# Attention logits by two stacked products instead of three, with value-tile chunks between the indexer's heads

## The edit

The high and the low part of a query head now stand one above the other on the 128 partitions (64 each), and the key part is repeated in both halves, so one matmul against the keys' high part gives high by high and low by high, and a second against the keys' low part gives the rest (and low by low). The masks go. To get to this layout, the split parts are written into a buffer `tw`, and for every rotated tile but the indexer's key SyncE issues eight transfers within SBUF of 32 partitions each (a query tile 590 KB in all, a key tile 1.7 MB); the indexer's key is the same in both halves and needs none. TensorE waits for the transfers instead of the split. The indexer's heads of one query tile alternate with chunks of the next value tile. SyncE now follows the common schedule, with the weight loads and the transfers in one order; the store of the prompt's values moves from GpSimd's queue to ScalarE's.

```diff
-    for t in (4, 3, 2, 0, 1):
-        s += [("v", t, KC // 2 if t == 3 else 0, KC)]
-        if t == 4:
-            s += [("vpart", 3, 0, KC // 2)]
-        if t != 1:
-            s += [("idx", t, h) for h in range(IH)] + [("idxmask", t)]
+    s += [("v", 4, 0, KC)]
+    for t, following in ((4, 3), (3, 2), (2, 0), (0, 1)):
+        s += [("vpart", following, 0, 2)]
+        for h in range(IH):
+            s += [("idx", t, h)]
+            if h < KC - 3:
+                s += [("vpart", following, h + 2, h + 3)]
+            elif h == KC - 3:
+                s += [("v", following, KC - 1, KC)]
+        s += [("idxmask", t)]
         topk(2)
+    topk(2)
...
+            def spread(c):
+
+                name, r = CH[c], ROPE_AT[CH[c]]
+                sp.wait_ge(rope_hi, r + 1)
+                sp.wait_ge(rope_lo, r + 1)
+                rope_dst_free(sp, name)
+                for x in range(2):
+                    for m in range(2):
+                        own = slice(64 * x + 32 * m, 64 * x + 32 * m + 32)
+                        for y in range(2):
+                            to = slice(64 * x + 32 * y, 64 * x + 32 * y + 32)
+                            if name in KT_AT:
+                                dst, src = kz_of(name)[to, :, m, :], tw[own, r % 2, :, :]
+                            else:
+                                dst, src = q_of(name)[to, m, :], tw[own, r % 2, y ^ m, PAST:KEYS]
+                            sp.dma_start(dst.bitcast(F32), src.bitcast(F32)).then_inc(spread_in[r % 2], 16)
...
-            for c in range(RAW, C_OUT + 10):
+            def further(c):
+
                 load(c)
...
+            for c in range(RAW, 2 * RAW):
+                further(c)
+            for s in SCHED:
+                if s[0] == "end":
+                    further(s[1] + 2 * RAW)
+                elif s[0] == "split":
+                    r = ROPE_AT[CH[s[1]]]
+                    if r:
+                        spread(s[1])
+                    if r + 2 < len(ROPES) and ROPES[r + 2] in KT_AT:
+                        load_keys(ROPES[r + 2])
+            for c in range(AT[("wo", 0)] + 2 * RAW, C_OUT + 10):
+                further(c)
...
-                    dst = kz_of(name)
-                    for m in range(2):
-                        ins = act.activation(dst[:, 0, m, :], ro[:, r % 2, :], ACT.Copy, scale=hmask[:, m:m + 1])
-                    ins.then_inc(rope_hi, 1)
+                    dst = (tw[:, r % 2, :, :] if r else ki[:, :, :])[:, 0, :]
+                    act.activation(dst, ro[:, r % 2, :], ACT.Copy).then_inc(rope_hi, 1)
...
-                    dst = kz_of(name)
-                    for m in range(2):
-                        ins = v.scalar_tensor_tensor(out=dst[:, 1, m, :], in0=ro[:, r % 2, :], scalar=hmask[:, m:m + 1],
-                                                     in1=dst[:, 0, m, :].bitcast(F32), op0=ALU.mult, op1=ALU.subtract)
-                    ins.then_inc(rope_lo, 1)
+                    dst = tw[:, r % 2, :, :] if r else ki[:, :, :]
+                    v.tensor_tensor(dst[:, 1, :], ro[:, r % 2, :], dst[:, 0, :].bitcast(F32), ALU.subtract).then_inc(rope_lo, 1)
...
                     if ix == 0:
-                        pe.wait_ge(rope_lo, N_KI)
+                        pe.wait_ge(rope_lo, 1)
+                        for r in range(N_KI - 2, N_KI):
+                            wait_spread(pe, r)
...
-                    pe.wait_ge(rope_lo, last_rope(g) + 1)
+                    if t == 4:
+                        wait_spread(pe, last_rope(g))
+                        wait_spread(pe, ROPE_AT[("kb", g) if diff else ("ka", 0)])
...
-def logits(pe, dst, qh, ql, kt, m, t):
+def logits(pe, dst, q, kt, t):
 
     n = NMOV[t]
-    q, k = slice(QCOL[t], QCOL[t] + P), slice(KCOL[t], KCOL[t] + n)
-    pe.matmul(dst, qh[:, q], kt[:, 0, m, k], start=True, stop=False)
-    pe.matmul(dst, ql[:, q], kt[:, 0, m, k], start=False, stop=False)
-    return pe.matmul(dst, qh[:, q], kt[:, 1, m, k], start=False, stop=True)
+    cols, keys = slice(QCOL[t], QCOL[t] + P), slice(KCOL[t], KCOL[t] + n)
+    pe.matmul(dst, q[:, cols], kt[:, 0, keys], start=True, stop=False)
+    return pe.matmul(dst, q[:, cols], kt[:, 1, keys], start=False, stop=True)
```

More of the change, by code:

```diff
@@ L41 @@
 BW = 512
+SPREADS = 8
 TOPK_P, TOPK_S = min(256, NP_ // 4), min(256, (PAST + NS) // 4)
@@ L279, in build @@
         ct, _ = sb("ct", [P, KC, 2])
-        hmask, _ = sb("hmask", [P, 2])
         wis, _ = sb("wis", [P, 5, IH])
@@ L309, in build @@
         assert A1 <= nc.sbuf_usable_end, (A1, nc.sbuf_usable_end)
-        qi_h, n = sb("qi_h", [P, 4, T], F32R, A0)
-        qi_l, n = sb("qi_l", [P, 4, T], F32R, n)
+        qi, n = sb("qi", [P, 4, 2, T], F32R, A0)
         oT, _ = sb("oT", [P, KC, T], F32, A0)
-        ki, e = sb("ki", [P, 2, 2, KEYS], F32R, n)
+        ki, _ = sb("ki", [P, 2, KEYS], F32R, n)
+        e = n + 2 * 2 * KEYS * 4
         ob, off_gz1 = sb("ob", [P, 20, P], F32, n)
@@ L339, in build @@
         gz = [sb("gz0", [P, T], F32, n)[0], sb("gz1", [P, T], F32, off_gz1)[0]]
-        assert n + T * 4 <= nc.sbuf_usable_end, (n, nc.sbuf_usable_end)
+        assert off_gz1 + T * 4 <= e
+        tw, n = sb("tw", [P, 2, 2, KEYS], F32R, n + T * 4)
+        assert n <= nc.sbuf_usable_end, (n, nc.sbuf_usable_end)
         raw0, n = sb("raw0", [P, RAW0, 1024], F32, A0)
@@ L480, in build @@
         cache_in = [sem(f"cache_in{i}") for i in range(len(KTILES))]
+        spread_in = [sem(f"spread_in{i}") for i in range(2)]
         k_out = [sem(f"k_out{i}") for i in range(len(KTILES))]
@@ L713, in kz_of @@
             name, j = c
-            return ki if name == "ki" else (kz1 if name == "kb" and j % 2 else kz0)
+            return kz1 if name == "kb" and j % 2 else kz0
         def q_of(c):
@@ L718, in q_of, with wait_spread @@
             if name == "qi":
-                return qi_h[:, j, :], qi_l[:, j, :]
-            t = q1 if j % 2 else q0
-            return t[:, 0, :], t[:, 1, :]
+                return qi[:, j, :, :]
+            return (q1 if j % 2 else q0)[:, :, :]
+        def wait_spread(eng, r):
+            eng.wait_ge(spread_in[r % 2], 16 * SPREADS * ((r + 1) // 2))
         def q_scale(c):
@@ L840, in _ @@
                         load_gates(i + 1)
-                if c - 2 > AT[KTILES[0]] and c - 2 < C_OUT and CH[c - 2] in KT_AT:
-                    load_keys(CH[c - 2])
+            for c in range(RAW, 2 * RAW):
[11 more added lines that the diff above has]
+                further(c)
             wait_used(sp, AT[("gb", KC - 1)])
@@ L894, in _ @@
             act.dma_start(ct[:, :, :], a["cT"]).then_inc(c_in, 16)
-            for dst, src in ((ident, "ident"), (bada, "bada"), (gains, "gains"), (lamv, "lamv"), (hmask, "hmask")):
+            for dst, src in ((ident, "ident"), (bada, "bada"), (gains, "gains"), (lamv, "lamv")):
                 act.dma_start(dst[...], a[src]).then_inc(misc_in, 16)
@@ L974, in rope_split @@
                 act.wait_ge(rope_o, r + 1)
-                rope_dst_free(act, name)
+                if r >= 3:
+                    wait_spread(act, r - 2)
                 if name in KT_AT:
@@ L979, in rope_split @@
                     act.wait_ge(cache_in[k], 16)
-                    dst = kz_of(name)
-                    for m in range(2):
-                        ins = act.activation(dst[:, 0, m, :], ro[:, r % 2, :], ACT.Copy, scale=hmask[:, m:m + 1])
-                    ins.then_inc(rope_hi, 1)
-                else:
-                    act.activation(q_of(name)[0], ro[:, r % 2, PAST:KEYS], ACT.Copy, scale=q_scale(name)).then_inc(rope_hi, 1)
+                    dst = (tw[:, r % 2, :, :] if r else ki[:, :, :])[:, 0, :]
+                    act.activation(dst, ro[:, r % 2, :], ACT.Copy).then_inc(rope_hi, 1)
+                else:
+                    act.activation(tw[:, r % 2, 0, PAST:KEYS], ro[:, r % 2, PAST:KEYS], ACT.Copy, scale=q_scale(name))\
+                       .then_inc(rope_hi, 1)
             def gate_evac(name, d):
@@ L1050, in _ @@
                         act.dma_start(o["v_s"], vt[0:NS, 2, 0:VW]).then_inc(vs_out, 16)
+                    elif t == 1:
+                        act.dma_start(o["v_p"], vt[:, 3:7, 0:VW]).then_inc(vp_out, 16)
                 elif s[0] == "idx":
@@ L1336, in _ @@
                         lo(c + RING)
-                elif s[0] == "v" and s[1] == 1:
-                    pool.wait_ge(pj_act, taken(tile_of[("v", 1)], "A"))
-                    pool.dma_start(o["v_p"], vt[:, 3:7, 0:VW]).then_inc(vp_out, 16)
             for d in range(KC):
@@ L1437, in _ @@
                 v.tensor_tensor(acc0[:, :], acc0[:, :], sq0[:, kc, :], ALU.add).then_inc(acc_ready, 1)
-            v.wait_ge(misc_in, 16 * 5)
+            v.wait_ge(misc_in, 16 * 4)
             link(v.tensor_tensor(lamv[:, 0:2, :], lamv[:, 0:2, :], lamv[:, 2:4, :], ALU.mult))
@@ L1512, in rope_lo_part @@
                 if name in KT_AT:
-                    dst = kz_of(name)
```

(18 more changed lines are left out.)

## The computation

```python
# indexer of branch A: 8 heads of 64, one shared key
s = einsum('bqhd,bld->bqhl', qi, ki)
score = einsum('bqhl,bqh->bql', relu(s), wi) * IDX_SCALE       # then mask and top-k
# branch A: GQA attention over the selected keys (8 query heads, 2 key heads)
logits = einsum('bqkgd,bqjkd->bqkgj', qg, kg) * ATTN_SCALE     # softmax, times values
# branch B: differential attention, 4 heads of two halves of 64
logits = einsum('bqhcd,blhcd->bhcql', qb, kb) * ATTN_SCALE     # two softmaxes, a = p0 - lam * p1
```

## The kernel as it stood

| | |
|---|---|
| median of 3 runs (lowest, highest) | 974.53 us (973.52, 974.74) |
| span of the profiled execution | 972.2 us |
| TensorE matmul busy | 924.9 us, 95% |
| VectorE busy | 583.5 us, 60% |
| ScalarE busy | 462.0 us, 48% |
| GpSimd busy | 340.0 us, 35% |

### Its profile

How to read it: one execution, slowest core, us unless ns; L and a number is a source line. 1 busy time by engine, 2 the same in 40 slices (tenths; PEclk the granted TensorE clock), 3 DMA queues, 4 the chain that set the end, 5 groups by cost and what they waited for, 6 DMA issues and landing times. The chain is left out here.

```text
span 972.2 us, 17664 instructions
## 1 busy us (share of the span) xinstructions
PE 924.9 (95%) x6864; PEld 877.0 (90%) x6864; DVE 583.5 (60%) x1107; ACT 462.0 (48%) x889; POOL 340.0 (35%) x193
## 2 busy tenths in 40 slices
PE   4899999999999999999999999999999999999995
PEld 1688898899998999988888889999999999999995
DVE  5767559897975333243300589999999999200006
ACT  4655334556467555353333674544454547322121
POOL 2031005556363322134444241333333331544450
PEclk9899999999999999999999999999999999999998
DMA  9831013331421013157865501332222322222202
GB/s 364 316 126 49 8 67 97 104 108 62 124 91 68 23 56 128 62 215 278 313 215 177 181 1 44 113 105 87 88 88 91 112 90 90 64 86 90 91 30 98
DMA packets 35619, 111.84 MB, mean 115 GB/s; under 512 B 4240, under 2 KB 9360, under 8 KB 35280
## 3 DMA queue, kind: packets, MB, share of 16 engines
q1 hardware_dynamic: 31152, 102.48, 30.9%
q10 hardware_dynamic: 4112, 6.93, 1.9%
q0 software_dynamic: 272, 1.31, 0.3%
HBM read 100.38 MB, written 10.32 MB: 114 GB/s over the span
## 5 line engine op out<-in xcount | busy, mean ns | idle before, releaser
L1321 POOL TENSOR_TENSOR wlo<-raw,whi 128x1024 fp32r<-128x1024 f32 x53 | 133.1, 2511 | 229.4 <-ACT whi L888 220.1
L1983 PE MATMUL pj<-hh,whi 128*128 128x288 f32 x544 | 124.9, 311 | 5.5 <-ACT zs L969 2.5
L1983 PE MATMUL pj<-hh,wlo 128*128 128x288 f32 x544 | 117.2, 297 | 0.0
L1983 PE MATMUL pj<-hl,whi 128*128 128x288 f32 x544 | 117.0, 297 | 0.0
L1378 POOL TENSOR_TENSOR op_lo<-ssum,op_hi 128x512 fp32r<-128x512 f32 x40 | 53.8, 1366 | 148.5 <-PE pj L2237 131.8
L1983 PEld LDWEIGHTS pj<-hh,whi 128*128 128x128 f32 x544 | 87.4, 192 | 8.3 <-issue 3.5
L1983 PEld LDWEIGHTS pj<-hl,whi 128*128 128x128 f32 x544 | 88.2, 190 | 0.0
L1983 PEld LDWEIGHTS pj<-hh,wlo 128*128 128x128 f32 x544 | 88.1, 190 | 0.0
L1209 ACT ACTIVATE op_hi<-ssum 128x512 fp32r<-128x512 f32 x80 | 50.2, 628 | 72.1 <-DVE ssum L1712 54.4
L1921 DVE RECIPROCAL rstd<-rms 128x288 f32<-128x288 f32 x2 | 3.9, 1953 | 122.3 <-ACT rms L1143 122.3
L1387 POOL TENSOR_TENSOR dlo<-rawd,dhi 128x1408 fp32r<-128x1408 f32 x14 | 46.6, 3328 | 84.4 <-ACT dhi L1269 84.4
(11 more groups left out here) (300 smaller groups left out, 2797.0 us busy)
## 6 DMA issues: line engine op xcount, KB each, us to landing
raw<-in_w_s SPq DMA_DIRECT2D x54, 512.0 KB, 4.3
sraw<-in_w_s SPq DMA_DIRECT2D x40, 512.0 KB, 4.3
rawa<-in_w_ada SPq DMA_DIRECT2D x32, 512.0 KB, 6.1
rawd<-in_w_d SPq DMA_DIRECT2D x16, 704.0 KB, 4.1
raw<-in_w_ada SPq DMA_DIRECT2D x16, 512.0 KB, 10.2
g_raw<-gz ACTq DMA_DIRECT2D x16, 288.0 KB, 2.1
gate<-g_raw SPq DMA_DIRECT2D x8, 576.0 KB, 3.8
rawv<-in_w_v SPq DMA_DIRECT2D x8, 324.0 KB, 4.9
```

Of the source, the lines that this page charges most:

```text
L1321: pool.tensor_tensor(rest, raw_of(c), whole.bitcast(F32), ALU.subtract).then_inc(w_lo, 1)
L1983: ins = mm(pj[tile % 2][:, h, 0:HALF], w[:, slot(c), b:b + P], x[:, kc, h * HALF:(h + 1) * HALF], start=(kc == first and w is whi and x is ...
```

## A guess before measuring

TensorE was taken to bound the kernel almost everywhere; about 25.5 us gained less 17 us added by transfers gave net 8.5 us faster, near 966 us, range 956 to 976 (faster 0.81, same 0.06, slower 0.13).

## On the chip

Change in run time: +6.8%.

| | before | after |
|---|---|---|
| median (lowest, highest), us | 974.63 (973.52, 975.03) | 1040.21 (1037.51, 1043.45) |
| ratio to before, 95% interval | | 1.0677 [1.0655, 1.0700] |
| span of the profiled execution, us | 972.2 | 1041.6 |
| TensorE matmul busy, us | 924.9 | 921.6 |
| mean granted TensorE clock of the execution, of full speed | 0.989 | 0.948 |

The kernel became 65.6 us slower; the two profiled executions, from which the lines of both kernels are read, are 69.4 us apart. From the last attention unit's logits on, the two traces are alike (574.6 and 575.4 us to the end); the loss lies between the indexer and there.

A forecast was written before the change was run, and what follows sets the result against it.

The forecast's parts named there:

- What the removed third product and the filled indexer bring: Attention and indexer: 12.6 us from 80 fewer matmuls, about 11 us from four indexer tiles; about 25.5 with VectorE's 2.
- the further 2 us forecast from a freer VectorE: Where VectorE is full, its shorter key splits may give TensorE 2 us.
- VectorE's key parts fall to half or less: VectorE's splits of the keys, 17.8 us at 2.3 us each, were to fall to half or less.
- What the transfers put on the path: Between split and first logits: 4.5 us lost at the indexer, about 4 at the first attention group, 8.5 at seven later.
- The length of one tile's transfers: A query spread of 590 KB was sized by a load of 576 KB that landed in 3.8 us.
- The time to spare: Seven later attention groups: queries split one period ahead, 5 to 7 us before use, so 1.2 us lost at each.
- The clock: At the starts that await transfers, the forecast counted only the time lost and gave no term for a lower clock.
- The way to the other side: Eight transfers per tile, in turn with weight loads, take 6 to 8 us; nine stalls, 32 us, 981 us; slower 0.13.

## Afterwards

### Why the prediction was wrong

The forecast was 8.5 us faster, 966 us; the change made the kernel 65.6 us slower, 1040.21 against 974.63. The main cause: TensorE waits 78.5 us, at nine places, for the transfers that bring split queries and keys into the stacked layout, and its clock is at half for some microseconds after each wait. With the same matmuls and no transfers the kernel took 949.33 us (before 974.88), and with all the transfers issued, into DRAM, but not awaited 949.49 us. Awaiting them therefore costs about 91 us, and no other part of the change showed a cost.

- **What the removed third product and the filled indexer bring, forecast 25.5 us together: held.** Without transfers the kernel was 25.6 us faster than before (ratio 0.9737 [0.9722, 0.9751]). The matmul cost was taken from the distance of starts (0.23 us for 512 columns), not from the duration (0.40 us), and the sum came out. In that run the first attention logits came 12.6 us earlier (about 11 was forecast for the indexer), and the stretch of the attention's logits took 12.7 us less (12.6 was forecast for the matmuls); the further 2 us forecast from a freer VectorE do not show. So that the sum fits to 0.1 us is in part luck. The chunks between the heads alone, with three products, gave 6.7 us.
- **VectorE's key parts fall to half or less: missed, but small.** They went from 17.8 to 11.3 us: one split took 2.8 us where each of the two halves had taken 2.3. Why was not looked into.
- **What the transfers put on the path, forecast 17 us: this step failed, by a factor of five (about 91 us).** The forecast had 4.5 us at the indexer, 4 at the first attention group and 8.5 at the seven later groups together; the waits are 10.6, 15.1 and 52.8 us, and the lower clock comes on top. It failed in three terms.
  1. *The length of one tile's transfers.* It was sized as one load, by bytes (576 KB landed in 3.8 us). A query tile is eight transfers of 72 KB, each 0.5 to 1.2 us of SyncE's queue and a median of 2.9 us (indexer) or 3.6 us (attention) to landing. At the indexer's start 10.7 us pass from the end of the split to the first logits: 3.1 behind the transfers of the query before, a cache load and a weight load, 5.3 of issuing, 2.3 of landing. At the first attention group it is 16.8 us, since the query's eight stand behind the key tile's eight and the DMA engines are busy all the time (1.03). With an eighth of the bytes and the same number of transfers, into DRAM, 42.1 of the 78.5 us of waits stayed, so about half of them or more is count and order, not bytes: most of it where TensorE awaits query tiles alone (20.2 of 27.3 us), less where a key tile goes ahead (21.9 of 51.1). The Trainium skill (DMA: Bandwidth & Descriptors, Anatomy of one DMA) gives about 2.0 us for the fixed part of a DMA whatever its size, on another issue path; the transfers of 9 and 26 KB in that run landed after medians of 1.6 to 2.4 us, which agrees.
  2. *The time to spare.* The forecast had the later queries split a period ahead, with 5 to 7 us until their use, and so 1.2 us lost at each. In the kernel before, the split of a group's query ended only 0.2 to 2.0 us before its first logits, at all eight groups. So nearly the whole transfer time became wait: 4.7 to 11.3 us at each of the seven later groups. The timeline of the kernel before showed it, VectorE's split and TensorE's first logits of the last group:

```profile
374.82 0.76 DVE L1520 SCALAR_TENSOR_TENSOR q<-ro,q 128x576 fp32r<-128x576 f32 x1 [1.90 <-ACT q L985]
...
376.42 0.48 PE L2300 MATMUL lg<-kz,q 128*128 128x512 f32 x1
```
  3. *The clock.* The forecast priced a wait at its length. After the waits the granted clock is 0.50 (1.2 of 2.4 GHz), for 5.4 us after the first and 3.7 us after the second. With the waits filled by spare matmuls the clock stayed at 1.00 there and the kernel took 1026.31 us, 13.9 less, although spare work and waits together were 2.3 us longer than the waits they replaced; between the profiled executions it was 18.5 us less. So the lower clock cost some 16 to 21 us on top of the waits.
- **The way to the other side, named as 981 us: the right mechanism, undersized.** It had eight transfers issuing in turn on one queue with the weight loads, and stalls of 3 to 4 us at nine starts. Its 6 to 8 us for eight transfers fit a query tile (7.6 us from first issue to use at the indexer's start), but hardly any of them was hidden: the stalls are 8.7 us on average (78.5 / 9), and the clock comes on top.

The sum of the parts: 25.6 us gained, 75.7 us of waits (78.5 less the 2.8 that the first products of logit blocks wait without the transfers too), and 16 to 21 us of lower clock. That makes 66 to 71 us slower, against 65.6 us between the medians and 69.4 between the profiled executions.

What stays open is how much of the rest of the wait the bytes make, and how much the destination. The runs separate it in part: an attention query's transfer held the queue for a median of 0.42 us into DRAM, with all of its bytes as with an eighth, and 0.59 us within SBUF; it landed after 2.9, 1.6 and 3.6 us. A key tile's transfer held the queue for 0.97, 0.43 and 0.69 us. Full transfers into DRAM that TensorE awaits were not run. Splitting the queries earlier, or fewer and larger transfers, was not tried.

### What to carry to other kernels

Before putting a transfer between a producer and TensorE, read in the trace how long each consumer already stands after its producer; that gap, not the period of the schedule, is what can hide a transfer, and here it was 0.2 to 2.0 us. Price a layout change made of small transfers by their number on the issuing queue, by what stands ahead of them there, and by the fixed landing time, and add the half clock after each wait. A test that keeps the transfers but waits for none of them shows in one run what the latency alone costs.

### What was not expected of the hardware

Issuing one transfer of 32 partitions within SBUF held SyncE's queue for 0.5 to 1.2 us (72 KB) and 0.6 to 1.9 us (208 KB), while a weight load of 512 KB took 0.33 us ahead of a key tile's transfers (at 145.20) and 1.06 us behind them (at 154.18). Eight transfers of 72 KB therefore occupied the queue longer (5.0 us) than one load of 576 KB took to land (3.8 us). With such transfers in flight the DMA engines were fully busy (1.03) at 204 GB/s, half of what the loads at the kernel's start moved at the same share (406 GB/s at 1.02). The Trainium skill (DMA: Bandwidth & Descriptors, Rules for kernel authors) advises to coalesce small transfers; the rows agree, with eight of 72 KB taking 7.6 us from first issue to use (81.09 to 88.64) where one of 576 KB, from DRAM, landed in 3.8 us.
